# Zero-padded queries: 64-row score products become 128-row products in a hybrid decoder layer

**Profiler page.** One profiled execution on the slowest core, in us unless ns is written; L12 is line 12 of the kernel. 1 busy time (PEld: TensorE's weight loads), 2 busy tenths in 40 slices (PEclk: granted clock), 3 DMA queues, 4 the chain that ended last, 5 costly groups with the idle time before them and its releaser, 6 DMA issues. The chain is left out here.

```text
span 1521.0 us, 34565 instructions; the slowest of 8 cores (1513.0 to 1521.0 us)
## 1 busy us (share of the span) xinstructions
PE 1342.9 (88%) x11182; PEld 771.8 (51%) x11336; DVE 815.8 (54%) x2253; ACT 963.7 (63%) x1647; POOL 320.5 (21%) x464
## 2 busy tenths in 40 slices
PE   3686689988589999899998999989997898999997
PEld 2343355555355566555665556545554444444453
DVE  2889477899454333643235532355323565666664
ACT  4676478887256777567775767756787544444442
POOL 6643078888300001000010000010001100000000
PEclk9988799999799999999999999999999999999999
DMA  9852000032000003000030000030003613333423
GB/s 208 216 139 70 1 2 2 2 36 22 2 2 2 1 2 29 2 2 2 2 29 2 2 1 2 2 29 2 2 2 29 125 52 118 107 129 126 137 84 111
DMA packets 72572, 69.66 MB, mean 46 GB/s; under 512 B 30288, under 2 KB 64208, under 8 KB 72400
## 3 DMA queue, kind: packets, MB, share of 16 engines
q1 hardware_dynamic: 39120, 52.34, 10.8%
q0 software_dynamic: 33280, 15.10, 8.5%
HBM read 65.75 MB, written 16.78 MB: 54 GB/s over the span
## 5 line engine op out<-in xcount | busy, mean ns | idle before, releaser
L1105 ACT ACTIVATE pt<-psw 128x1024 bf16<-128x1024 f32 (+1 forms) x576 | 510.2, 963 | 180.3 <-PE psw L1043 177.4
L1060 PE MATMUL psw<-V,pt 128*128 128x129 bf16 x4224 | 344.0, 222 | 11.9 <-DVE osb L1158 6.2
L1060 PEld LDWEIGHTS psw<-V,pt 128*128 128x128 bf16 x4224 | 242.5, 98 | 136.6 <-issue 131.3
L1043 PE MATMUL psw<-qd,shared 64*128 64x512 bf16 (+3 forms) x1152 | 214.8, 367 | 6.2 <-ACT pt L1105 2.6
L995 POOL TENSOR_TENSOR dsm<-dsm,dmhalf 128x4 f32<-128x4 f32 x32 | 32.3, 1010 | 726.4 <-DVE dsm L1185 726.4
L1021 PE MATMUL psw<-hT,shared 128*128 128x512 bf16 x688 | 167.2, 382 | 16.6 <-POOL V L992 6.5
L367 PE MATMUL psw<-hT,wm_bf 128*128 128x512 bf16 x488 | 129.5, 407 | 13.7 <-ACT zs L629 5.3
L1346 PE MATMUL psw<-hT,shared 128*128 128x512 bf16 x484 | 117.7, 386 | 4.0 <-PEq L936 1.7
L1021 PEld LDWEIGHTS psw<-hT,shared 128*128 128x128 bf16 x768 | 71.2, 98 | 83.1 <-issue 14.9
L1043 PEld LDWEIGHTS psw<-qd,shared 64*128 64x128 bf16 x1152 | 59.4, 92 | 97.6 <-issue 50.7
L1215 DVE TENSOR_TENSOR pt<-pt,mask_bf 128x256 bf16<-128x256 bf16 x128 | 37.0, 289 | 103.2 <-ACT pt L1105 102.8
(11 more groups left out here) (201 smaller groups left out, 2093.3 us busy)
## 6 DMA issues: line engine op xcount, KB each, us to landing
hT<-x SPq DMA_DIRECT2D x32, 512.0 KB, 6.1
out<-hT SPq DMA_DIRECT2D x32, 512.0 KB, 3.3
shared<-w_in POOLq DMA_DIRECT2D x24, 256.0 KB, 7.2
kT<-x SPq DMA_DIRECT2D x9, 512.0 KB, 6.4
zs<-x SPq DMA_DIRECT2D x8, 512.0 KB, 6.6
scr<-x SPq DMA_DIRECT2D x8, 512.0 KB, 6.5
vc<-x SPq DMA_DIRECT2D x7, 512.0 KB, 6.5
shared<-w_kv POOLq DMA_DIRECT2D x8, 256.0 KB, 8.6
```

The lines of the kernel that those rows point to most:

```text
L1043: x = pe.matmul(pair(s)[:, m, f:512], lhsT=keys(h, kb * 128, 128)[r, :], rhs=qdb[(8 * h + g) % NQ][r, f:512], start=True, stop=True, skip_ ...
L1060: x = pe.matmul(ps[4 + a // 3][:, (a % 3) * 129:(a % 3 + 1) * 129], lhsT=ptb[s % NP][:, m, t * 128:(t + 1) * 128], rhs=V1b[h % 2][:, kb, : ...
L1105: act.activation(out=ptb[s % NP][:, :, f:512], in_=pair(s)[:, :, f:512], func=AF.Exp).then_inc(d_exp, 1)
```

**Timings so far.**

| what | value |
|---|---|
| median time of 3 runs | 1521.72 us |
| span of the profiled execution, slowest core | 1521.0 us |
| spans of the 8 cores | 1513.0 to 1521.0 us |
| busy over the span | PE 1342.9, ScalarE 963.7, VectorE 815.8, GpSimd 320.5 us |
| stretch 431.60 to 1171.50 us (739.90 us) | PE 700.09, ScalarE 522.71, VectorE 294.23 us busy, granted clock 0.99 |

**Task.**

```python
# per batch element: S = 4096, 4 heads, each with two 64-wide query/key maps (m = 0, 1) and one 128-wide value
for j in range(S_ // Q_BLOCK):
    lo, hi = j * Q_BLOCK, (j + 1) * Q_BLOCK
    s = jnp.einsum('bhmqd,bhmkd->bhmqk', q[:, :, :, lo:hi], k[:, :, :, :hi]) * 64 ** -0.5
    p = jax.nn.softmax(jnp.where(mask, s, -jnp.inf), axis=-1)
    pd = p[:, :, 0] - lam * p[:, :, 1]
    outs.append(jnp.einsum('bhqk,bhkd->bhqd', pd, v[:, :, :hi]))
# then per head: rmsnorm, times silu(z); around it an mLSTM group, a memory cross-attention
# group, one output projection, the residual and a last rmsnorm
```

**Change tried.** Each query buffer becomes two planes of 128 partitions: plane 0 holds the map 0 queries in partitions 0 to 63 and zeros below, plane 1 zeros and then the map 1 queries. The zeros are written once. Both score products then use all 128 rows of the keys with their plane. The evacuation of a query projection becomes two instructions of 64 partitions. To make room, the probability buffers go from 4 to 3, the query buffers from 5 to 4, and the gate's scratch `tz` lies in the constants' tile. TensorE waits for GpSimd's memsets and the zeros behind its first 12 projections and no longer ahead of them.

```diff
-    LA, NP, NPRO, NQ = 2, 4, 12, 5
+    LA, NP, NPRO, NQ = 2, 3, 12, 4
...
-        qdb = [sbuf(es, "qd%d" % i, [128, 512], BF16) for i in range(NQ)]
+        qdb = [sbuf(es, "qd%d" % i, [128, 2, 512], BF16) for i in range(NQ)]
...
-        tz = sbuf(es, "tz", [128, 512], F32)
+        tz = cstt
...
                 for m in range(2):
-                    r = slice(64 * m, 64 * m + 64)
-                    x = pe.matmul(pair(s)[:, m, f:512], lhsT=keys(h, kb * 128, 128)[r, :],
-                                  rhs=qdb[(8 * h + g) % NQ][r, f:512], start=True, stop=True, skip_group_check=True)
+                    x = pe.matmul(pair(s)[:, m, f:512], lhsT=keys(h, kb * 128, 128),
+                                  rhs=qdb[(8 * h + g) % NQ][:, m, f:512], start=True, stop=True, skip_group_check=True)
...
-            pe.wait_ge(d_init, 1)
             for i in range(NPRO):
                 project(i)
+            pe.wait_ge(d_init, 1)
+            pe.wait_ge(d_zero, 1)
...
+            for i in range(NQ):
+                dve.memset(qdb[i][64:128, 0, :], 0.0)
+                m = dve.memset(qdb[i][0:64, 1, :], 0.0)
+            m.then_inc(d_zero, 1)
...
-                    dve.tensor_scalar(out=qdb[n % NQ][:], in0=o[:], scalar1=0.125, scalar2=None, op0=ALU.mult).then_inc(free, 1)
+                    dve.tensor_scalar(out=qdb[n % NQ][0:64, 0, :], in0=o[0:64, :], scalar1=0.125, scalar2=None, op0=ALU.mult)
+                    dve.tensor_scalar(out=qdb[n % NQ][64:128, 1, :], in0=o[64:128, :], scalar1=0.125, scalar2=None,
+                                      op0=ALU.mult).then_inc(free, 1)
```

More of the change, by code:

```diff
@@ L78, in build_nc @@
         ydT = sbuf(top, "ydT", [128, 4, S_LEN], BF16)
-        diff_stage(nc, sbuf, sem, ps, psw, win_v, part, mask_bf, ident_bf, hT, ydT,
+        diff_stage(nc, sbuf, sem, ps, psw, win_v, cstt, part, mask_bf, ident_bf, hT, ydT,
                    shared, d_w, c_w)
@@ L892, in _, with diff_stage @@
             back(NT - 1)
-def diff_stage(nc, sbuf, sem, ps, psw, win_v, part, mask_bf, ident_bf, hT, ydT,
+def diff_stage(nc, sbuf, sem, ps, psw, win_v, cstt, part, mask_bf, ident_bf, hT, ydT,
                shared, d_w, c_w):
-    d_init, d_lam, d_lam_a = sem("d_init"), sem("d_lam"), sem("d_lam_a")
+    d_init, d_zero, d_lam, d_lam_a = sem("d_init"), sem("d_zero"), sem("d_lam"), sem("d_lam_a")
     d_rot, d_z = sem("d_rot"), sem("d_z")
```

**Forecast.** The prediction took TensorE's program order as the bound, with ScalarE close behind, and summed 1522 + 4 (full steps) - 11 (diagonal) + 9 (bank loop) + 1 (evacuation, masks, earlier projections) to about 1524 us, range 1509 to 1541.

**After the run.** Change in run time: +1.7%.

The changed kernel takes 1549.23 us (median), the kernel before 1522.29 us beside it on the same chip: ratio 1.017, 95% interval 1.0158 to 1.0182. It is slower by 27 us. The profiled execution has a span of 1547.4 us on its slowest core (core 2; before it was core 4 with 1521.0 us).

The account below looks back on a forecast made before the run.

Parts of the forecast that it names:

- the doubled columns: Score products in 448 full steps: 0.43 us of columns instead of 0.21, both gaps removed, costing about 4 us.
- the bank loop: Scores, exponential, scores two steps on: 1.84 us against TensorE's 1.77, so about 100 projections cost 0.09 us each, 9 us.
- the diagonal steps: Steps with 384, 256 and 128 score columns: about 0.34 us saved in each of 32 blocks, 11 us less.
- the split query evacuation and the later masks: VectorE's query copy in two instructions, and masks coming later: 1 or 2 us added.
- three probability buffers: Cost nothing, as the fourth only covers what TensorE's order has already finished.

**Why the prediction was wrong.**

The stretch spoken of below goes from the first to the last start of a score product. The forecast was 1524 us, in a range of 1509 to 1541 us, with a small loss or none as the likeliest case; the kernel took 1549.23 us, slower by 1.7%. The main cause of the loss is two waits around products whose own columns cost next to nothing: TensorE waits for the exponentials in the loop through the two score banks, and for VectorE, which the split query evacuation holds up. The stretch grew from 740.2 to 764.7 us.

With one query evacuation in place of two the changed kernel's stretch was 754.1 us, 10.6 less. Exponentials cut to 384 of 512 columns a map off the diagonal took another 18.4 us from it (735.7), but only 9.2 us from the kernel before (731.0). So of the 13.9 us that the doubled columns and the small parts (fewer probability and query buffers, a moved wait) cost, 9.2 are the bank loop, and 4.7 stayed. These differences hold a disturbance: in three places of ten steps each, at the start of the second, third and fourth head, TensorE's granted clock was at its lower level for a part of the time, and the length of the three together differs by up to 3.6 us between the cores of one run. Outside these 30 steps the split is 7.8 us, the bank loop 14.0 and the remainder 3.4, which is 25.2 together; the 30 steps themselves took a little under 1 us less than before. The second account is the cleaner one, but what the edits do inside the three places is not shown.

- **That the doubled columns cost TensorE next to nothing in a full step** (0.89 us against 0.88, 4 us in all) was right. Before, the two half-row products ran side by side, but each change between half-row and full-row products cost about 0.1 us, twice a step: the values started 0.32 us behind scores of 0.21 us of columns, the next scores 0.56 us behind values that need 0.45. After, both gaps are gone and the second product's 0.21 us fill them; full steps with a projection take 2.612 us in the median in both kernels. With the exponentials shortened in both, the full steps outside the three places took 2.8 us more in all. The Trainium skill, "TensorEngine Tiling (Array Packing)", section "Key Properties", says that changing the tiling mode drains the TensorE; the gaps of 0.1 us that go with the change agree. Its section "Theoretical Speedup" gives up to 2 times for a small dimension of 64 or less; in this kernel, which goes into the mode and out of it in each step, the measured gain is nil.

- **That the diagonal steps would give 11 us back failed, and it is the term that missed by most.** The step of the sum was that a step gets shorter by what TensorE saves. The 86 steps with cut scores outside the three places took 90.1 us before and 90.8 after (90.7 with one evacuation). Some of the last diagonal steps did get shorter (0.46 us for 0.61), others longer (0.82 for 0.62). The timelines show the reason at one of the longer ones, before and after:

```profile
726.81 0.28 PE L1043 MATMUL psw<-qd,shared 64*128 64x256 bf16 x2
...
727.25 1.11 ACT L1105 ACTIVATE pt<-psw 128x512 bf16<-128x512 f32 x2 [1.58 <-PE psw L1043]
...
727.59 0.23 PE L1043 MATMUL psw<-qd,shared 64*128 64x128 bf16 x2
...
728.21 0.39 PE L1043 MATMUL psw<-qd,shared 64*128 64x512 bf16 x2
```

```profile
736.17 0.38 PE L1042 MATMUL psw<-qd,shared 128*128 128x256 bf16 x2
...
736.70 0.95 ACT L1105 ACTIVATE pt<-psw 128x512 bf16<-128x512 f32 x2 [1.62 <-PE psw L1042]
...
736.84 0.27 PE L1042 MATMUL psw<-qd,shared 128*128 128x128 bf16 x2
...
736.95 0.51 PE L1059 MATMUL psw<-V,pt 128*128 128x129 bf16 x6
...
737.66 0.59 PE L1042 MATMUL psw<-qd,shared 128*128 128x512 bf16 x2 [0.20 <-ACT pt L1105]
```

  The scores to values distance fell to 0.11 us, but the next scores wait for the exponential of two steps before. In both kernels they start 0.36 us behind its end (it takes the first 0.60 us of the merged line), and it began 0.53 us behind its scores in place of 0.44, because these took longer. The step takes 0.82 us where it took 0.62. Seven of the 32 blocks show this step. There, what TensorE saves on the diagonal it gives back as a wait for ScalarE; the other cut steps were not taken apart one by one.

- **That the bank loop would begin to bind was right in kind, but its 9 us were too few.** It was put at 0.76 + 1.02 + 0.06 = 1.84 us for two steps. Measured are 0.75 us from scores to exponential, 1.02 us for it, and 0.14 us to the next scores: 1.91 us, against two steps of 0.885. The loop also bound in part before the change already, which the forecast left out: shorter exponentials gave that kernel 9.2 us, 7.0 outside the three places. What the change adds to the loop is 14.0 us outside them, 9.2 over the whole stretch.

- **That the split query evacuation and the later masks would cost 1 or 2 us failed too.** No wait was counted for it. It cost 8.2 us alone in the kernel before, and its removal gave 10.6 us in the change (8.6 and 7.8 outside the three places). VectorE is busy only 40% of the attention on average, but not there: in 19 of 32 blocks the query projection's evacuation falls right ahead of the copy that frees an output bank and of the mask on the diagonal, and TensorE waits for both. With the split alone put into the kernel before, one such wait for the mask was 0.92 in place of 0.17 us.

- **That three probability buffers cost nothing** was right within about 1 us: with the smaller buffers alone the stretch was 740.2 us, as before, and 1.2 us longer outside the three places.

- The terms of the forecast as written, 4 - 11 + 9 + 1, give 3 us and 1525, where 1524 was said; and five exponentials in 4.48 us start some 0.87 us apart, where 0.91 was read. Neither changes the outcome.

Over the whole stretch the sum of the runs is, from the kernel before: 10.6 + 9.2 + 4.7 = 24.5 us, where 3 us had been forecast. About 2.5 us of the measured 27 lie outside of it and are not assigned, as the spread between cores is as large.

**What to carry to other kernels.**

When TensorE is packed with half-row products between full-row ones, read the distance from their start to the next product's: where it exceeds the columns, the packing pays a gap on either side, and what it saves may be nothing; but what replaces it has a longer latency (0.75 us from scores to exponential here, where it had been about 0.55), and a loop through two banks (product, exponential, wake-up) must be added up against two steps before the change is made. The price of an extra instruction on a half-idle engine is read from the places where it falls, not from the busy share: splitting the VectorE copy by partitions doubled its time here (0.68 and 0.69 us for 0.69). A saving on an engine in a stretch where another sets the pace is not to be put into the sum, as the 11 us of the diagonal show. And before small differences between runs are taken as terms, look at the granted clock in the places that differ.

**What the runs showed that was not expected.**

- The same copy of 512 columns from PSUM takes 0.68 to 0.69 us on 64 partitions and 0.69 us on 128.
- A memset of 64 x 512 bf16 elements took 0.48 us on VectorE, and began every 0.63 us; eight of them held the first evacuation back until 408.03 us, without TensorE waiting for it.
- The profile put 16.2 us of ScalarE's waits down to the values although the engine had been waiting for the scores; the distance from scores to exponential, 0.75 us as elsewhere, tells it.
- With the smaller buffers alone, a core whose granted clock was 0.90 in the tail, where another had 0.97, took 1534.7 us where that one took 1512.1, with the stretch of score products equal to 0.1 us.
- From the end of an exponential to the scores that wait for it, TensorE took 0.14 us in a full step, and 0.36 us at the first step of a block, where it passes two more semaphores; both kernels agree in this. That the extra semaphores are the cause is not shown.
- In the attention the granted clock fell to 1.2 GHz in one, two or all of the same three places in every kernel, for different times: 17.1 us in all in the kernel before, 3.4 to 10.2 us in the changed one with one evacuation.
